# Idle products spaced 3, 3, 2, 2, 1, 2, and the last two steps' v rows gathered and used in two column halves

## The chip, the cores and the metric

The kernel runs on the 8 cores of one Trainium2 chip. Each core computes 64 of the 512 tokens from start to end and exchanges nothing with the others. The time is the device time of the slowest core in microseconds, median of three runs. The profile is that of one further execution, on its slowest core.

## The reference

One layer of a decoder over x (512 x 1024, float32): a mixer of retention and sliding-window attention is added to x, then the PEER experts, then a gated embedding. What matters here is the last two.

```
h = rmsnorm(x, g_ffn)
# top 16 of 128 x 128 experts for each of 8 heads, by product keys: expert[t, h, k], gate[t, h, k]
act = gelu(sum_d h[t, d] * emb_u[expert][d]) * gate
x  += sum over h, k of act * emb_v[expert]
x  += sigmoid(rmsnorm(x, g_ple) @ w_ple_gate) * (p @ w_ple_proj)
```

So each token reads 128 rows of emb_u and 128 of emb_v, 1024 floats each, by indices that are known only at run time.

## The kernel before, in words

A core's 64 tokens are two batches of 32 (`BATCHES`, `BT`). A partition holds one token and one quarter of the heads, so a *step* takes one expert for each of 128 (token, two-head group) pairs: 64 steps (`STEPS`), 32 for each batch. The table `uv` in memory holds the u and the v row of an expert side by side, 8 KB. For step j:

- GpSimd issues one indirect DMA (L991) that gathers 128 rows of 8 KB into `rows[j % 13]`, once the products of step j - 13 are done.
- VectorE multiplies the u half with the normed tokens and sums (`dot`, L1287), ScalarE takes the gelu (L1169), and VectorE writes `diag[j % 4]`, a 128 x 32 matrix that carries gelu times gate and folds the quarters of heads onto 32 tokens (`weigh`, L1295).
- TensorE multiplies `diag` with the v half, in four products of 256 columns (L1100). Product q goes to partitions 32q to 32q + 31 of the bank `Y[b]`, so that partition quarter q holds columns 256q to 256q + 255 of the 32 tokens. All steps of a batch accumulate in that bank.

The last two steps (`LAST = 2`) are gathered apart: the table seen as rows of 4 KB, first the two u halves, then the two v halves (L998), by indices in `row_idx` that VectorE computes (L1342, L1343). Their dots come before their diagonals, and TensorE waits for the v half by itself (L1096).

After the products of steps 56 to 61 TensorE runs idle products (`keep_awake`, L1066): three each time, 128 x 128 weights of zeros on 512 columns, into a bank that nobody reads. In the trace a product in float32 leaves two records. After step 60 come the 16 records of the embedding product of batch 1 (`embedding`, L1036).

After step 63, for batch 1:

- VectorE adds bank and residual into x2 in two blocks of 128 columns (`residual`, L1304); ScalarE squares each block and sums (`square`, L1131).
- TensorE transposes the two blocks (`turn_residual`, L1043), VectorE multiplies them with the gain into h3T (`keep_residual`, L1310). The first block makes the chunks 0, 2, 4, 6 of the 1024 columns, the second the odd ones.
- TensorE multiplies h3T with the gate weights (`gate_products`, which calls `batch_product`, L264) in two pieces of the output's columns, 192 and 64 of each quarter (`PIECES`). Between the even and the odd chunks of the first piece stands the product for the mean square (L1058).
- VectorE takes the inverse (`inverse`, L1316, L1318), ScalarE the root (L1136), loads the table of the sigmoid (L1137) and applies it to each piece (L1141), VectorE multiplies with the embedding and adds (`finish`, L1326, L1328), and SyncE stores each piece (L978).

Each engine runs its own stream in the order of the code; the order is written out by hand, and semaphores join the streams. So what stands earlier in a stream holds all that follows it.

Of the kernel before, what the change touches and what calls it, by code (L numbers as in the profile page):

```python
# [30 lines left out]
P = 128  # L31
# [873 lines left out]
def experts(nc, sem, psum, w, shared, uv, out):  # L905
# [3 lines left out]
    EMBED_AT = (BATCH_STEPS - 2, STEPS - 4)  # L909
    AWAKE_AT = range(STEPS - 8, STEPS - 2)  # L910
    AWAKE = 3
    LAST = 2
# [3 lines left out]
    with ExitStack() as ctx:  # L916
        def sb(name, shape, dt=F32):
# [17 lines left out]
        idx = sb("idx", [P, STEPS], U32)  # L935
        row_idx = sb("row_idx", [P, 2, LAST], U32)
        gate = sb("gate", [P, STEPS])
# [13 lines left out]
            sem(n) for n in ("panel_full", "q_kept", "qT_full", "qT_done", "sc_full", "sc_read"))  # L951
        last_u, last_v = ([sem(f"last_{x}_landed{i}") for i in range(LAST)] for x in "uv")
        row_idx_done = sem("row_idx_done")
# [27 lines left out]
        @block.gpsimd  # L981
        def _(pool):
            pool.iota(iota_i[:, :], pattern=[[1, FEW]], base=0, channel_multiplier=0).then_inc(iota_done, 1)
            for j in range(STEPS - LAST):
                if j % TOPK in HANDED_ON:
                    pool.wait_ge(idx_done, j // TOPK * len(HANDED_ON) + HANDED_ON.index(j % TOPK) + 1)
                if j == ROWS - len(w.free_late):
                    pool.wait_ge(panel_full, ROUNDS - 1)
                if j >= ROWS:
                    pool.wait_ge(y_done, j - ROWS + 1)  # L990
                pool.indirect_dma_start(rows[j % ROWS], None, uv, bass.IndirectOffsetOnAxis(idx[:, j:j + 1], 0))\  # L991
                    .then_inc(landed[j % ROWS], 16)
            pool.wait_ge(row_idx_done, 2)
            for k, sems in enumerate((last_u, last_v)):
                for i in range(LAST):
                    j = STEPS - LAST + i
                    pool.wait_ge(y_done, j - ROWS + 1)
                    pool.indirect_dma_start(rows[j % ROWS][:, k * D:(k + 1) * D], None, uv.rearrange("e (k d) -> (e k) d", k=2),  # L998
                                            bass.IndirectOffsetOnAxis(row_idx[:, k, i:i + 1], 0)).then_inc(sems[i], 16)

        @block.tensor
        def _(pe):
# [37 lines left out]
            def turn_residual(b):  # L1040
                for c, cols in enumerate(BLOCKS):
                    pe.wait_ge(x2_done, 2 * b + c + 1)
                    pe.transpose(X2T[c][:, 0:P], x2[:, b, cols], ident[:, :]).then_inc(x2T_full, 1)  # L1043

            def gate_products(b):
                for u in range(U_GATE, U_GATE + 4):
# [14 lines left out]

            def keep_awake():

                pe.wait_ge(zeros_set, 1)
                for n in range(AWAKE):
                    pe.matmul(IDLE[:, :], zeros[:, 0:P], zeros, start=True, stop=True)  # L1066
# [5 lines left out]
            for r in range(1, ROUNDS):  # L1072
# [3 lines left out]
                if g:  # L1076
# [3 lines left out]
                    .then_inc(panel_full, 1)  # L1080
            for j in range(STEPS):
                for r in range(1, ROUNDS):
                    if j == BEGIN[r]:
                        turn_queries(r)
                    if j == BEGIN[r] + 1:
                        scores(r)
                if j == COPY_AT:
                    copy(1)
                if j == BATCH_STEPS + 1:
                    turn_residual(0)  # L1090
                if j == BATCH_STEPS + 3:
                    gate_products(0)

                pe.wait_ge(diag_done, j + 1)
                if j >= STEPS - LAST:
                    pe.wait_ge(last_v[j - STEPS + LAST], 16)  # L1096
                b, first, last_step = j // BATCH_STEPS, j % BATCH_STEPS == 0, (j + 1) % BATCH_STEPS == 0
                for q in range(QUARTERS):
                    at = D + q * QW
                    last = pe.matmul(Y[b][quarter(q), 0:QW], diag[j % 4][:, :], rows[j % ROWS][:, at:at + QW],  # L1100
                                     start=first, stop=last_step)
                last.then_inc(y_done, 1)
                if j in EMBED_AT:
                    embedding(EMBED_AT.index(j))
                if j in AWAKE_AT:
                    keep_awake()
            turn_residual(1)
            gate_products(1)

        @block.scalar  # L1110
        def _(act):
# [59 lines left out]
            keep_embedding(1)  # L1171
            square(1)
            sigmoids(1)

        @block.vector
        def _(dve):
# [153 lines left out]
            for j in range(STEPS):  # L1330
# [7 lines left out]
                if j == BEGIN[-1] + 2:  # L1338

                    last = idx[:, STEPS - LAST:STEPS]  # L1340
                    dve.wait_ge(idx_done, len(HANDED_ON) * ROUNDS)
                    dve.tensor_scalar(row_idx[:, 0, :], last, 1, None, ALU.logical_shift_left).then_inc(row_idx_done, 1)  # L1342
                    dve.tensor_scalar(row_idx[:, 1, :], last, 1, 1, ALU.logical_shift_left, ALU.bitwise_or)\  # L1343
                       .then_inc(row_idx_done, 1)
                    dve.memset(zeros, 0.0).then_inc(zeros_set, 1)
# [12 lines left out]
            for j in range(STEPS - LAST, STEPS):  # L1358
                weigh(j)
            for stage in (residual, keep_residual, inverse, finish):  # L1360
                stage(1)

# [82 lines left out]
```

## Time and profile before

| | |
|---|---|
| median of three runs | 322.67 us (322.45 to 323.51) |
| the profiled execution, whole time | 323.83 us |
| its span, slowest core (core 2) | 322.0 us |
| spans of the eight cores | 318.5 to 322.0 us |
| TensorE busy | 210.1 us, 65% |
| VectorE busy | 189.2 us, 59% |
| ScalarE busy | 78.6 us, 24% |
| moved by DMA | 100.45 MB, 312 GB/s over the span |

The span is the time from a core's first to its last instruction; the whole time of the execution is 1.8 us more. The DMA engines are busy nearly throughout, up to about 305 us, and the last 13 us move nearly nothing. TensorE's granted clock is given as a share of full speed: 1.00 is 2.4 GHz, 0.50 is 1.2 GHz. It is 0.50 through most of the expert steps and 1.00 at the end.

### The profile page before, as it was taken

The page shows a single profiled execution, that of the slowest core. Times are in us where ns is not written, and L with a number is a line of the kernel's source. Part 1 is how long each engine was busy: PE and PEld are TensorE (multiplying, and loading weights), DVE is VectorE, ACT ScalarE, POOL GpSimd, SP SyncE. Part 2 cuts the span into 40 slices and gives each one's busy share as a digit, 9 for nine tenths or more (in the row PEclk, how much of TensorE's full clock was granted, in tenths as well). Part 3 has the DMA queues.
Part 4 walks back from the last instruction along what each step waited for, and adds up shares of the span by engine and source line. Part 5 has one row for each costly group of instructions (what it writes and reads, how often), then busy time and mean ns, then how long its engine had stood idle before and what let it go on. Part 6 is the DMA issues. An engine that isn't in the chain of part 4 may idle for free.

```text
span 322.0 us, 4774 instructions; the slowest of 8 cores (318.5 to 322.0 us)
## 1 busy us (share of the span) xinstructions
PE 210.1 (65%) x1846; PEld 110.5 (34%) x1846; DVE 189.2 (59%) x524; ACT 78.6 (24%) x174; POOL 84.2 (26%) x77
## 2 busy tenths in 40 slices
PE   8999998999997582156406644066744333439995
PEld 3688875788544250011100411012300000003334
DVE  2475894610215909888888577868285546545532
ACT  3474318542113021211121211212510000000033
POOL 0000040500001707068305542033256434300000
PEclk9999999999999998555555765555865555557999
DMA  6999999999998999999999999999999999999910
GB/s 127 317 326 303 317 343 337 334 342 338 336 338 301 332 302 336 343 340 339 347 338 336 342 340 346 311 337 347 328 308 350 312 339 337 337 347 336 324 49 18
DMA packets 16583, 100.45 MB, mean 312 GB/s; under 512 B 2480, under 2 KB 3760, under 8 KB 5040
## 3 DMA queue, kind: packets, MB, share of 16 engines
q0 software_dynamic: 9504, 67.11, 61.8%
q1 hardware_dynamic: 7056, 33.03, 31.3%
q8 instruction: 15, 0.25, 0.3%
q14 instruction: 8, 0.07, 0.1%
HBM read 99.87 MB, written 0.26 MB: 311 GB/s over the span
## 4 chain that ended last, share of the span: by engine, by line
DMA 29%; DVE 20%; PE 14%; issue 4%; ACT 2%; DVEq 0%; POOLq 0%
DMA rows<-uv,idx 21%; DMA w_raw<-uv,idx 8%; PE bank L1066 6%; DVE w_raw L1287 3%; PE bank L1100 3%; PE bank L264 3%; DVE rows L1287 2%; DVE few_hit L1244 2%; ACT gelu L1169 1%; DVE diag L1295 1%; DVE top_i L1223 1%; DVE top_i L1258 1%; DVE rest L1251 1%; DVE top_s L1255 1%; DVE pos L1267 1%
## 5 line engine op out<-in xcount | busy, mean ns | idle before, releaser
L1100 PE MATMUL bank<-w_raw,diag 128*32 128x256 f32 x352 | 42.3, 571 | 79.3 <-DVE diag L1295 79.3
L991 POOL DMA_INDIRECT w_raw<-uv,idx x42 | 47.2, 1124 | 80.5 <-PE bank L1100 60.0
L1287 DVE SCALAR_TENSOR_TENSOR w_raw<-w_raw,h 128x1024 f32<-128x1024 f32 x44 | 53.8, 1223 | 16.8 <-DMA w_raw<-uv,idx 16.4
L1100 PEld LDWEIGHTS bank<-w_raw,diag 128*32 128x32 f32 x352 | 8.5, 131 | 109.9 <-DVE diag L1295 107.1
L1169 ACT ACTIVATE gelu<-dots 128x1 f32<-128x1 f32 x64 | 13.0, 203 | 125.4 <-DVE w_raw L1287 83.3
L1295 DVE TENSOR_SCALAR diag<-fold,gelu,gate 128x32 f32<-128x32 f32 x64 | 24.6, 385 | 26.1 <-ACT gelu L1169 26.0
L1100 PE MATMUL bank<-rows,diag 128*32 128x256 f32 x160 | 19.8, 585 | 17.8 <-DVE diag L1295 17.8
L1287 DVE SCALAR_TENSOR_TENSOR rows<-rows,h 128x1024 f32<-128x1024 f32 x20 | 24.4, 1220 | 10.2 <-DMA rows<-uv,idx 10.2
L991 POOL DMA_INDIRECT rows<-uv,idx x20 | 22.4, 1122 | 19.6 <-PE bank L1100 17.2
L1066 PE MATMUL bank<-few_hit 128*128 128x512 f32 x36 | 18.4, 652 | 0.0
L478 PE MATMUL bank<-w_hi,hT 128*128 128x512 f32 x64 | 17.9, 391 | 0.4 <-ACT w_hi L183 0.4
L216 PE MATMUL bank<-w_hi,hT 128*128 128x512 f32 (+1 forms) x48 | 17.1, 370 | 1.1 <-ACT w_hi L197 1.1
L217 PE MATMUL bank<-w_hi,hT 128*128 128x512 f32 (+1 forms) x48 | 16.5, 356 | 0.0
L264 PE MATMUL bank<-w_raw,ownT 128*32 128x256 f32 x160 | 13.0, 382 | 5.1 <-DVE ownT L277 3.5
L1100 PEld LDWEIGHTS bank<-rows,diag 128*32 128x32 f32 x160 | 3.9, 134 | 33.6 <-DVE diag L1295 31.4
L478 PEld LDWEIGHTS bank<-w_hi,hT 128*128 128x128 f32 x64 | 11.9, 188 | 3.6 <-issue 1.2
L220 PE MATMUL bank<-w_lo,hT 128*128 128x512 f32 (+1 forms) x48 | 11.0, 357 | 0.2 <-DVE w_lo L203 0.2
L235 PE MATMUL bank<-w_raw,ownT 128*64 128x256 f32 x96 | 10.8, 381 | 0.0
L478 PE MATMUL bank<-w_lo,hT 128*128 128x512 f32 x32 | 10.5, 390 | 0.0
L216 PEld LDWEIGHTS bank<-w_hi,hT 128*128 128x128 f32 x48 | 9.1, 189 | 3.3 <-ACT w_hi L197 1.4
L771 DVE SCALAR_TENSOR_TENSOR hT<-space,gcol,hT 128x512 fp32r<-128x512 f32 x8 | 5.6, 748 | 7.8 <-ACT hT L644 7.8
L1066 PEld LDWEIGHTS bank<-few_hit 128*128 128x128 f32 x36 | 6.9, 206 | 9.4 <-issue 9.4
(206 smaller groups left out, 322.7 us busy)
## 6 DMA issues: line engine op xcount, KB each, us to landing
w_raw<-wts SPq DMA_DIRECT2D x19, 1024.0 KB, 21.0
over_tokens<-wts SPq DMA_DIRECT2D x4, 1024.0 KB, 18.5
over_hi<-wts SPq DMA_DIRECT2D x2, 1024.0 KB, 17.4
space<-xT_win SPq DMA_DIRECT2D x2, 512.0 KB, 7.3
w_raw<-wts SPq DMA_DIRECT2D x2, 512.0 KB, 9.8
space<-xT_win SPq DMA_DIRECT2D x1, 1024.0 KB, 14.0
kq<-wts SPq DMA_DIRECT2D x1, 1024.0 KB, 12.3
over_lo<-wts SPq DMA_DIRECT2D x1, 1024.0 KB, 22.8
```

What stands on the lines that cost most here:

```text
L216: pe.matmul(out, ah, bh, start=(start and n == 0), stop=False)
L217: pe.matmul(out, al, bh, start=False, stop=False)
L220: last = pe.matmul(out, ah, bl, start=False, stop=(stop and n == many - 1))
L235: last = pe.matmul(out[half(n), 0:HB], a[:, h * HC + c, :], w.place[u0 + h][:, c * BANK + n * HB:c * BANK + (n + 1) * HB], start=(h + c == ...
L264: last = pe.matmul(out[quarter(q), 0:cols.stop - cols.start], aT[:, k, :], unit(q // 2, k // HC)[:, at + cols.start:at + cols.stop], start ...
L478: last = pe.matmul(kv_bank(b)[:, :], x[:, k, tokens(b)], high[k // HC][:, at], start=(k == 0 and x is hT_hi and high is w.hi), stop=(k == ...
L991: pool.indirect_dma_start(rows[j % ROWS], None, uv, bass.IndirectOffsetOnAxis(idx[:, j:j + 1], 0))\
L1066: pe.matmul(IDLE[:, :], zeros[:, 0:P], zeros, start=True, stop=True)
L1100: last = pe.matmul(Y[b][quarter(q), 0:QW], diag[j % 4][:, :], rows[j % ROWS][:, at:at + QW], start=first, stop=last_step)
L1169: act.activation(gelu[:, j:j + 1], dots[:, j:j + 1], ACT.Gelu).then_inc(gelu_done, 1)
L1287: dve.scalar_tensor_tensor(out=u, in0=u, scalar=1.0, in1=h2[j // BATCH_STEPS][:, :], op0=ALU.mult, op1=ALU.mult, accum_out=dots[:, j:j + 1 ...
L1295: dve.tensor_scalar(diag[j % 4][:, :], fold[:, 0:BT], gelu[:, j:j + 1], gate[:, j:j + 1], ALU.mult, ALU.mult).then_inc(diag_done, 1)
```

## The change

`AWAKE` becomes a table of steps: three idle products after steps 56 and 57, two after 58 and 59, one after 60 and two after 61. The table `uv` is seen as rows of 2 KB for the v parts of the last two steps; GpSimd gathers u, then the left halves of v, then the right halves, each with its own semaphore. The last two steps leave the loop of TensorE. In their place stand, in this order: the left output products of both steps (two quarters each), the left transposes, the gate products of the first piece on the left chunks (0 to 3), then the right output products, the right transposes, the second piece on the left chunks, the mean square (one product, as ScalarE now sums a whole row of a half at once), and both pieces on the right chunks. VectorE's and ScalarE's work goes by halves of partitions in the same way.

```diff
-    AWAKE_AT = range(STEPS - 8, STEPS - 2)
-    AWAKE = 3
+    AWAKE = {STEPS - 8: 3, STEPS - 7: 3, STEPS - 6: 2, STEPS - 5: 2, STEPS - 4: 1, STEPS - 3: 2}
...
-            pool.wait_ge(row_idx_done, 2)
-            for k, sems in enumerate((last_u, last_v)):
+            pool.wait_ge(row_idx_done, 3)
+            for k, sems in enumerate((last_u, *last_v)):
+                at = slice(0, D) if k == 0 else slice(D + (k - 1) * D // 2, D + k * D // 2)
                 for i in range(LAST):
                     j = STEPS - LAST + i
                     pool.wait_ge(y_done, j - ROWS + 1)
-                    pool.indirect_dma_start(rows[j % ROWS][:, k * D:(k + 1) * D], None, uv.rearrange("e (k d) -> (e k) d", k=2),
+                    pool.indirect_dma_start(rows[j % ROWS][:, at], None,
+                                            uv.rearrange("e (k d) -> (e k) d", k=2 if k == 0 else 4),
                                             bass.IndirectOffsetOnAxis(row_idx[:, k, i:i + 1], 0)).then_inc(sems[i], 16)
...
+            def last_outputs(side):
+
+                for i in range(LAST):
+                    j = STEPS - LAST + i
+                    pe.wait_ge(diag_done, j + 1)
+                    pe.wait_ge(last_v[side][i], 16)
+                    for q in (2 * side, 2 * side + 1):
+                        at = D + q * QW
+                        last = pe.matmul(Y[1][quarter(q), 0:QW], diag[j % 4][:, :], rows[j % ROWS][:, at:at + QW],
+                                         start=False, stop=(j == STEPS - 1))
+                last.then_inc(last_y_done, 1)
+
+            def turn_last(side):
+                for c, cols in enumerate(BLOCKS):
+                    pe.wait_ge(x2_done, 2 + 2 * side + c + 1)
+                    pe.transpose(X2T[c][:, half(side)], x2[half(side), 1, cols], ident[half(side), half(side)])\
+                      .then_inc(x2T_full, 1)
+
+            def last_gate(i, side):
+                cols, chunks = PIECES[1][i], range(side * HC, (side + 1) * HC)
+                if i == 0:
+                    pe.wait_ge(h3T_done, 2 + 2 * (side + 1))
+                return batch_product(pe, GATE_BANKS[i], h3T[:, :, batch(1)], lambda panel, h: w.place[U_GATE + 2 * panel + h],
+                                     chunks, (0, KC - 1), cols)
+
+            def last_mean_square():
+                pe.wait_ge(sq3_done, 4)
+                pe.matmul(MS[:, 0:1], fold[:, :], sq3[:, 1, 0:1], start=True, stop=True).then_inc(ms3_full, 1)
...
-            turn_residual(1)
-            gate_products(1)
+            last_outputs(0)
+            turn_last(0)
+            last_gate(0, 0)
+            last_outputs(1)
+            turn_last(1)
+            last_gate(1, 0)
+            last_mean_square()
+            last_gate(0, 1).then_inc(gate_full, 1)
+            last_gate(1, 1).then_inc(gate_full, 1)
...
-            square(1)
+            for side in range(2):
+                act.wait_ge(x2_done, 2 + 2 * (side + 1))
+                act.activation(squares[1][half(side), :], x2[half(side), 1, :], ACT.Square, scale=float(D) ** -0.5,
+                               accum_out=sq3[half(side), 1, 0:1]).then_inc(sq3_done, 1)
...
-                    dve.tensor_scalar(row_idx[:, 1, :], last, 1, 1, ALU.logical_shift_left, ALU.bitwise_or)\
-                       .then_inc(row_idx_done, 1)
+                    for n in range(2):
+                        dve.tensor_scalar(row_idx[:, 1 + n, :], last, 2, 2 + n, ALU.logical_shift_left, ALU.bitwise_or)\
+                           .then_inc(row_idx_done, 1)
...
-            for stage in (residual, keep_residual, inverse, finish):
-                stage(1)
+            for side in range(2):
+                dve.wait_ge(last_y_done, side + 1)
+                for cols in BLOCKS:
+                    dve.tensor_tensor(x2[half(side), 1, cols], Y[1][half(side), cols], x1[half(side), 1, cols], ALU.add)\
+                       .then_inc(x2_done, 1)
+                for c in range(2):
+                    ks = slice(side * HC + c, (side + 1) * HC, 2)
+                    dve.wait_ge(x2T_full, 2 + 2 * side + c + 1)
+                    dve.tensor_tensor(h3T[:, ks, batch(1)], X2T[c][:, half(side)].rearrange("p (q t) -> p q t", q=2),
+                                      gcol[:, 2, ks].unsqueeze(2).broadcast_to([P, 2, BT]), ALU.mult)\
+                       .then_inc(h3T_done, 1)
+            inverse(1)
+            finish(1)
```

## Rows read from the trace of the kernel before

**Rows 1.** The spans of the cores: us, mean granted TensorE clock.

```profile
core 2: 322.0 us, clock 0.762
```

**Rows 2.** The chain that ended last, core 2: start us, us, what.

```profile
289.39 1.08 PE bank L1100 x8
...
294.63 0.57 PE bank L1100 x8
295.20 2.77 PE bank L1066 x6
...
305.23 0.86 PE bank L1036 x16
...
312.20 1.05 PE bank L1100 x16
...
313.27 0.30 DVE x L1304
```

**Rows 3.** Order of time, core 2: start, us, instructions, idle time before and its end.

```profile
301.13 0.30 DVE L1295 TENSOR_SCALAR diag<-fold,gelu,gate 128x32 f32<-128x32 f32 x1 [0.27 <-ACT gelu L1169]
...
304.36 0.30 DVE L1295 TENSOR_SCALAR diag<-fold,gelu,gate 128x32 f32<-128x32 f32 x1 [0.27 <-ACT gelu L1169]
...
306.13 1.22 DVE L1287 SCALAR_TENSOR_TENSOR w_raw<-w_raw,h 128x1024 f32<-128x1024 f32 x1
...
307.28 0.65 DVE L1295 TENSOR_SCALAR diag<-fold,gelu,gate 128x32 f32<-128x32 f32 x2
...
308.91 0.38 ACT L1126 ACTIVATE own<-bank 128x256 f32<-128x256 f32 x1
```

**Rows 4.** The gathers with row_idx, core 2.

```profile
L998 POOL DMA_INDIRECT w_raw<-uv,row_idx x4: 937/1300/1740, 269.9 to 275.5; - x4
...
DMA to landing us min/median/max: 33.1/33.4/35.0
```

**Rows 5.** Busy time by stretch, core 2; last three: granted clock, DMA share, GB/s.

```profile
307.00:307.50 0.50, 0.50 (x3) 0.26 (x2) 0.50 (x3) 0.11 (x1) 0.00 (x0) 1.00 0.40 164
...
320.60:321.40 0.80, 0.00 (x0) 0.00 (x0) 0.00 (x0) 0.00 (x0) 0.00 (x0) 1.00 0.54 152
```

**Rows 6.** The chain that ended last, core 1.

```profile
309.81 1.05 PE bank L1100 x16
```

**Rows 7.** Order of time after the last products, core 2.

```profile
313.27 0.49 DVE L1304 TENSOR_TENSOR x<-bank,x 128x128 f32<-128x128 f32 x2 [5.34 <-PE bank L1100]
...
313.62 0.53 PE L1043 MATMUL bank<-ident,x 128*128 128x128 f32 x2 [0.42 <-DVE x L1304]
...
314.42 1.51 PE L264 MATMUL bank<-over_tokens,ownT 128*32 128x192 f32 x32 [0.28 <-DVE ownT L1310]
315.86 0.61 PE L1058 MATMUL bank<-sq,fold 128*128 128x1 f32 x4
...
316.50 0.16 DVE L1316 TENSOR_SCALAR ms<-bank 128x1 f32<-128x1 f32 x1 [2.03 <-PE bank L1058]
...
318.41 0.77 ACT L1141 ACTIVATE h<-bank,rstd 128x192 f32<-128x192 f32 x2
```

**Rows 8.** Products on two column tiles, early in the kernel.

```profile
33.55 3.65 PE L235 MATMUL bank<-w_raw,ownT 128*64 128x256 f32 x32
```

**Rows 9.** Groups by shape, 311.5 to 322 us, core 2: busy us, mean ns, idle.

```profile
L264 PE MATMUL bank<-over_tokens,ownT 128*32 128x64 f32 x64 | 1.1, 219 | 0.0
```

**Rows 10.** The row indices: duration ns, start us.

```profile
L1343 DVE TENSOR_SCALAR row_idx<-idx x1: 160/160/160, 208.4 to 208.4; 128x2 uint32<-128x2 uint32 x1
```

**Rows 11.** Busy time by stretch, core 2: PE first, granted clock third from last.

```profile
230.00:235.00 5.00, 1.86 (x32) 0.64 (x24) 2.24 (x7) 3.02 (x5) 1.20 (x2) 1.00 1.00 305
235.00:240.00 5.00, 2.80 (x24) 0.56 (x24) 4.42 (x9) 0.41 (x2) 3.00 (x3) 0.52 0.98 308
...
312.00:316.00 4.00, 3.31 (x53) 1.96 (x52) 0.98 (x4) 0.69 (x4) 0.00 (x0) 1.00 0.00 0
```

**Rows 12.** Gate products of batch 0, before the clock rose.

```profile
224.72 3.64 PE L264 MATMUL bank<-over_tokens,ownT 128*32 128x256 f32 x32
```

More of the change, by code:

```diff
@@ L935, in experts @@
         idx = sb("idx", [P, STEPS], U32)
-        row_idx = sb("row_idx", [P, 2, LAST], U32)
+        row_idx = sb("row_idx", [P, 3, LAST], U32)
         gate = sb("gate", [P, STEPS])
@@ L951, in experts @@
             sem(n) for n in ("panel_full", "q_kept", "qT_full", "qT_done", "sc_full", "sc_read"))
-        last_u, last_v = ([sem(f"last_{x}_landed{i}") for i in range(LAST)] for x in "uv")
+        last_u, *last_v = ([sem(f"last_{x}_landed{i}") for i in range(LAST)] for x in ("u", "v_left", "v_right"))
+        last_y_done = sem("last_y_done")
         row_idx_done = sem("row_idx_done")
@@ L1060, in gate_products, with keep_awake @@
                     last.then_inc(gate_full, 1)
-            def keep_awake():
+            def keep_awake(products):
                 pe.wait_ge(zeros_set, 1)
-                for n in range(AWAKE):
+                for n in range(products):
                     pe.matmul(IDLE[:, :], zeros[:, 0:P], zeros, start=True, stop=True)
@@ L1080, in _ @@
                     .then_inc(panel_full, 1)
-            for j in range(STEPS):
+            for j in range(STEPS - LAST):
                 for r in range(1, ROUNDS):
@@ L1094, in _ @@
                 pe.wait_ge(diag_done, j + 1)
-                if j >= STEPS - LAST:
-                    pe.wait_ge(last_v[j - STEPS + LAST], 16)
-                b, first, last_step = j // BATCH_STEPS, j % BATCH_STEPS == 0, (j + 1) % BATCH_STEPS == 0
+                b, first, last_step = j // BATCH_STEPS, j % BATCH_STEPS == 0, j == BATCH_STEPS - 1
                 for q in range(QUARTERS):
@@ L1104, in _ @@
                     embedding(EMBED_AT.index(j))
-                if j in AWAKE_AT:
-                    keep_awake()
-            turn_residual(1)
-            gate_products(1)
+                if j in AWAKE:
+                    keep_awake(AWAKE[j])
+            last_outputs(0)
[7 more added lines that the diff above has]
+            last_gate(1, 1).then_inc(gate_full, 1)
         @block.scalar
```

## The prediction

> **What bounds the kernel now.** I read the spans of the cores first, then the chain that ended last, then the order of time of the last 40 us, and last the DMA. Core 2 ends last, at 322.0 us [rows 1]; all the working below is on core 2, and the others are compared with it at the end of the sum.
>
> The reader is to see in the chain [rows 2] that from 289.39 us to the end of the last output products at 313.25 there is nothing but TensorE: y products of line 1100 and the idle products of line 1066 take turns, and nothing that they wait for appears between them. A step costs 0.57 + 2.77 = 3.34 us on TensorE. (The chain puts a start behind the last end, 0.07 us later than the order of time does; the times below are those of the latter, 294.56, 297.90, 312.13.) The rows of the other engines [rows 3] say that TensorE is late: the diagonals of steps 62 and 63 are ready at 307.28 + 0.65 = 307.93, and their products start at 312.2. So 4.2 us of idle products stand before the last two steps.
>
> The gathers do not hold them either. The last of the four gathers with row_idx is issued at 275.5, and landing takes at least 33.1 us, which is 308.6 [rows 4]; from 307.0 to 307.5 the DMA share is already down to 0.40 [rows 5]. Data complete at 308.6, diagonals at 307.93, products at 312.13: the idle products set the end. Core 1 has the same chain, with its last products at 309.81 [rows 6], and in the other cores the blocks follow one another in the same way.
>
> Behind the products come 8.8 us (313.20 to 322.0) that no engine fills: residual, transposes, gate products, the mean square, its inverse and root, a table load, the sigmoid, two VectorE pairs and the store [rows 7].
>
> **Part 1, the spacing.** The idle products fall from 18 to 3+3+2+2+1+2 = 13. At full clock three of them take 2.77 us, so one is 0.923 us. Steps 56 and 57 keep three, so nothing changes up to the products of step 58 at 294.56 + 3.34 = 297.90, and the clock rises as before, inside the first group. Then: step 59 at 297.90 + 0.57 + 1.85 = 300.32; step 60 at 302.74 (its diagonal is ready at 301.43 [rows 3]); the embedding products (0.86) and one idle product put step 61 at 305.09 (diagonal at 304.36 + 0.30 = 304.66); two idle products after it end at 307.51. That is 5 x 0.923 = 4.6 us ahead of 312.13, and none of it is lost to a wait until then. What is late next is the diagonal of step 62, 307.6, and that of 63, 307.93, which depend on the u halves, the dots and the gelus. The left v halves are no later: the dot of step 63 ran at 306.13 without a wait for its u half, the four half gathers move in order, and from 306.1 to 308.6 both v rows land, so both left halves are there at about 307.4.
>
> **Part 2, the output products in two halves.** One side is two steps of two quarters. Is that half the price? The row of line 1100 has four quarters beside one another: 8 records in 0.57 us, 70 ns each. Line 235 has the same 256 columns with only two column tiles: 32 records in 3.65 us, 114 ns each, at full clock [rows 8]. So a side of 8 records costs 0.91 us by the two-tile row and 0.5 by half of the four-tile row; I take 0.91, because the shape is that of two tiles. Both sides together then cost some 1.9 us where 1.05 stands now. The left side: step 62 from 307.65 to 308.1, step 63 to 308.6.
>
> **Part 3, the left chain, which now stands ahead of the right products on TensorE.** Before, from the end of the products to the first gate product is 314.42 - 313.20 = 1.22 us. Now the gate waits for both transposed blocks, not one; the second block's addition ends 0.2 us after the first (0.49 for the pair, 0.30 for the first [rows 2, 3]), and both multiplications are of half the columns, so some 0.1 us more, 1.3: 309.9. Then last_gate(0, left), 16 products of 192 columns: the same count as now, 1.51 us [rows 7]: 311.4. The right output products are queued behind this. Their data came at 308.6, so they stand 2.9 us behind their data, and the halved gather buys nothing: right side 0.91 us, end R = 312.35.
>
> **Part 4, the right chain.** Additions 0.49 us, transposes and multiplications as on the left; the last transpose ends about R + 0.9. Then last_gate(1, left), 32 records of 64 columns, half of the 1.1 us that 64 records take [rows 9], ends near R + 1.5; by then ScalarE's square of the right half (0.4 + 0.19 us after the second addition, R + 1.2) is there. The mean square is one product instead of two (now 0.61 us for both with a 0.64 us way to VectorE; I take 0.35), so VectorE starts its inverse at R + 1.85 = 314.2. Now it starts it at 316.50, which is 3.3 us after the products. From there on nothing changes: inverse, root, table load, sigmoid, pairs, store, 322.0 - 316.50 = 5.5 us [rows 7]. The remaining gate products, 1.4 + 0.55 us, run from R + 1.8 and end near 316.2, and the first sigmoid starts 1.91 us after the inverse, at 316.1, so they are covered by the table load, as now.
>
> **What is hidden.** The gathers of 2 KB rows: two more indirect DMAs on GpSimd, 0.94 to 1.74 us each, behind the one issued at 275.5; they would be issued by about 280 and the queue reaches them after 306. Nothing else is queued on GpSimd. What a 2 KB row costs no row shows alone. With 4 KB rows the tail moves 164 GB/s at a share of 0.40, 410 at a full one; the store, rows of 768 and 256 bytes, 152 at 0.54, 281 at a full one [rows 5]. The 1.05 MB of v thus take 2.56 us at best and 3.73 at worst, 0 to 1.2 more, the upper end with the right half at 309.8, still 1.6 us before the right products; I take 0.1. The third row of indices is one more VectorE operation of 0.16 us [rows 10] at 208, a hundred us ahead of the end; what it could delay by is smaller than the 0.43 us that the diagonal of step 61 will be early. ScalarE's copy of the embedding ends at 309.29 [rows 3], just as the left additions end, and its square is wanted only at R + 1.5. If that cover were gone it would cost 0.1.
>
> **The sum.** End = 314.2 + 5.5 = 319.7, against 322.0: -2.3 us. In parts: -4.6 for five idle products; +2.3 for what follows (0.14 until the diagonal of step 62 is there; the two sides 1.9 for 1.07; the left wait and gate, 2.8, ahead of the right side; and 1.45 back, because 1.85 us stand between the products and the inverse where 3.3 stood). Core 1 is bound by TensorE in the same way [rows 6] and gains the same. The profiled execution took 323.83 us in all, 1.8 around its span of 322.0, so it would take 321.5; the median of the three runs is 322.67, 1.2 below that execution, and the same 2.3 off it give **320.4 us**.
>
> **Rivals.** *The sides are cheap.* If two quarters really cost half of four, and the left gate takes less than its row, each side saves 0.4: 319.5. For it: only half the records; against it: the 114 ns of line 235.
>
> *The turns between kinds of product cost.* TensorE changes between 32-column products, transposes of 64 rows and back four times more. Each such change now shows 0.28 us (ahead of the gate products) to 0.42 us (ahead of the transposes) of idle time of the array [rows 7], part of which is already in my 1.3. Four more at 0.3 make +1.2: 321.6. The Trainium skill, "TensorEngine Tiling (Array Packing)", Key Properties, says that changing the tiling mode, not only the tile, drains TensorE; by that rule this rival gains. The trace agrees as far as the idle times go but can't part a drain from a semaphore.
>
> *The clock falls (slower).* With fewer idle products and two more waits TensorE has gaps at 308.6 and 312.4. The granted clock fell at 235 after a stretch of 5 us with 1.86 us of PE work in it [rows 11]. If it fell before the left products, these steps would go at 1.08 us in place of 0.57 (at 289.39 and 294.63 [rows 2]): two sides +1.7; the left gate at 1.2 GHz, where 32 records of 256 columns took 3.64 us [rows 12], so some 2.7 of 192, +1.2; the narrow gate +0.5; and the rest of the gate would end after the table load, +0.6. Together +4.0, so -2.3 + 4.0 = +1.7: 324.4. It decides from a loss of clock before about 310; later than R it costs 1.1 and the change stays a gain. Against it: in the new tail some two thirds of the time is work, and now 3.31 of the 4 us from 312 are [rows 11], all at full clock.
>
> *The change's second half does nothing.* If the right products could run at their data, the split would gain; in this order they can't, and that is my forecast, not a rival. The opposite, that landing bounds: in a core whose v rows landed after 312.2, the idle products cost nothing now, the right products would start at their data, and only the 1.45 us of the right chain, less 0.4 for its side, would be gained: 321.6. Core 2 has them at 308.6; it needs 3.6 us more.
>
> **How the numbers follow.** Forecast (319.8 to 321.2) 0.52; cheap sides 0.13; turns between kinds, or small waits that add to 1 us or more, 0.18; landing or a shifted stream 0.07; clock 0.10. About 0.3% (1 us) is what can be told from no change. Faster means below 321.7: 0.52 + 0.13 + half of the third and most of the fourth, 0.77. Within: 0.13. Slower: the clock, 0.10. The range reaches down past the cheap sides with a DMA stream that happens to end earlier, 319.0, and up over the turns to 322.5.
>
> **What would show it.** Right: no idle products between about 307.5 and the left products; line 1100's kind of product on two quarters at some 0.9 us a side; the right side starting right behind 16 gate products and not at its data; one inverse 1.8 to 1.9 us after the right side; PE clock 1.0 up to the last gate product. Wrong: the left side waits for a v half beyond 308; the gate is still running when the table load ends; a clock of 0.5 after 308.

## The result, and the profile after

The changed kernel takes 320.53 us (median of 7 runs, 319.62 to 322.64), the kernel before 323.51 over its seven runs beside it. On this chip a die is at times slowed as a whole, whatever the kernel; the ratios and the counts of runs below leave such runs out, and where a reading rests on single cores it is from a die that was not slowed. The ratio is 0.994, 95% interval 0.9913 to 0.9967, so the changed kernel is 1.1 to 2.8 us faster. The profiled execution of after took 322.64 us with a span of 320.4 (core 1), against 323.83 and 322.0.

The chain that ended last, core 1 of after (start us, us, what), answers [rows 2]:

```profile
295.26 0.57 PE bank L1129 x8
295.83 2.77 PE bank L1097 x6
...
299.17 1.91 PE bank L1097 x4
...
305.00 1.06 PE bank L1097 x2
...
306.62 1.91 PE bank L1097 x4
308.54 1.01 PE bank L1055 x8
...
310.70 1.51 PE bank L264 x32
312.21 0.89 PE bank L1055 x8
...
313.47 0.48 PE bank L1062 x2
313.94 0.58 PE bank L264 x32
314.53 0.31 PE bank L1074 x2
314.84 1.93 PE bank L264 x64
...
316.78 0.43 ACT h L1177
```

L1129 are the products of the common steps, L1097 the idle ones, L1055 the output products by halves, L264 the gate products, L1062 the transposes, L1074 the mean square. From the products of step 57 to those of the last two steps are 308.54 - 295.26 = 13.28 us; before they were 312.20 - 294.63 = 17.57 [rows 2]. From there to the end of the span are 11.86 us; before 9.80. So 4.29 us were won by the spacing and 2.06 paid behind it, 2.2 net. The two spans lie only 1.6 us apart, and the missing 0.6 us is the clock's. The products of step 56 start 0.61 us earlier in this core (288.78 against 289.39), but the first group of idle products takes 1.24 us more, since the clock rises at its very end, at about 295.1, and in the kernel before inside it, at about 293.1. First this core, then core 2 of before (the chain, then the stretches with the granted clock third from last):

```profile
289.86 5.40 PE bank L1097 x6
294.00:295.00 1.00, 1.00 (x2) 0.00 (x0) 0.73 (x3) 0.20 (x1) 0.00 (x0) 0.50 0.98 311
```

```profile
290.47 4.16 PE bank L1066 x6
293.00:294.00 1.00, 1.00 (x3) 0.44 (x2) 0.71 (x1) 0.00 (x0) 0.00 (x0) 0.88 1.09 328
```

In the other seven cores of the changed kernel the clock rises between 287.7 and 291.9, and they end at 314.4 to 317.5: the slowest core is the one whose clock rose last. Whether its late clock made it the slowest, or both come of something else, isn't shown.

The order of time of the same stretch (start, us, engine, ..., idle before and who ended it) answers [rows 3] and [rows 7]:

```profile
307.88 0.65 DVE L1334 TENSOR_SCALAR diag<-fold,gelu,gate 128x32 f32<-128x32 f32 x2
...
309.57 0.48 DVE L1403 TENSOR_TENSOR x<-bank,x 64x128 f32<-64x128 f32 x2 [1.04 <-PE bank L1055]
...
313.12 0.50 DVE L1403 TENSOR_TENSOR x<-bank,x 64x128 f32<-64x128 f32 x2 [2.47 <-PE bank L1055]
...
314.88 0.16 DVE L1355 TENSOR_SCALAR ms<-bank 128x1 f32<-128x1 f32 x1 [0.67 <-PE bank L1074]
...
315.49 1.28 ACT L1173 ACT_TABLE_LOAD   x1
```

The reader is to see three things. The first diagonal is ready at about 308.2 and the second at 308.53; by the chain the idle products end at 308.53 and the output products start there, so TensorE is 0.3 us late for the first, where it was 4.5, and meets the second. VectorE stands idle for 2.47 us before the right additions: it waits for products that stand behind the left gate in TensorE's stream. And the inverse starts 1.8 us after the right side, where it was 3.3.

The stretches of the same core (PE first; the last three are granted clock, DMA share, GB/s) answer [rows 5, 11]:

```profile
308.00:310.00 2.00, 1.61 (x11) 0.47 (x9) 0.90 (x4) 1.86 (x3) 0.00 (x0) 1.00 0.02 6
310.00:312.00 2.00, 1.68 (x34) 1.23 (x36) 0.48 (x3) 0.51 (x2) 0.00 (x0) 1.00 0.00 0
312.00:314.00 2.00, 1.60 (x26) 0.75 (x20) 0.73 (x4) 0.35 (x2) 0.00 (x0) 1.00 0.03 8
```

The transfers are over long before the right products start at 312.2, and the clock holds at 1.00 through the new tail.

### The profile page after: what moved, and what is told of

Same layout as the page of the kernel before. It is cut to its first block, busy times and chain, and to the rows that moved or that the text cites. A ratio compares the mean times of both kernels' runs of the same rounds, so it can differ in the third digit from the quotient of the medians.

```text
span 320.4 us, 4761 instructions; the slowest of 8 cores (314.4 to 320.4 us)
## 1 busy us (share of the span) xinstructions
PE 208.6 (65%) x1836; PEld 109.4 (34%) x1836; DVE 190.5 (59%) x529; ACT 78.7 (25%) x174; POOL 88.5 (28%) x79
## 4 chain that ended last, share of the span: by engine, by line
DMA 28%; DVE 20%; PE 14%; issue 4%; ACT 2%; another core or an unknown queue 1%; DVEq 0%; POOLq 0%
DMA rows<-uv,idx 21%; DMA w_raw<-uv,idx 7%; PE bank L1097 5%; PE bank L264 5%; DVE w_raw L1326 3%; PE bank L1129 3%; DVE few_hit L1283 2%; DVE rows L1326 2%; ACT gelu L1205 1%; DVE diag L1334 1%; DVE top_i L1262 1%; DVE top_i L1297 1%; DVE top_s L1294 1%; DVE rest L1290 1%
## 5 line engine op out<-in xcount | busy, mean ns | idle before, releaser
L1129 PE MATMUL bank<-w_raw,diag 128*32 128x256 f32 x336 | 42.2, 592 | 79.3 <-DVE diag L1334 78.1
L1129 PEld LDWEIGHTS bank<-w_raw,diag 128*32 128x32 f32 x336 | 8.2, 134 | 110.0 <-DVE diag L1334 105.7
L1334 DVE TENSOR_SCALAR diag<-fold,gelu,gate 128x32 f32<-128x32 f32 x64 | 25.3, 396 | 23.8 <-ACT gelu L1205 23.8
L1129 PE MATMUL bank<-rows,diag 128*32 128x256 f32 x160 | 19.5, 576 | 17.7 <-DVE diag L1334 17.1
L991 POOL DMA_INDIRECT rows<-uv,idx x20 | 23.8, 1190 | 18.7 <-PE bank L1129 16.5
L264 PE MATMUL bank<-w_raw,ownT 128*32 128x256 f32 x160 | 13.9, 451 | 4.8 <-DVE ownT L277 4.8
L1129 PEld LDWEIGHTS bank<-rows,diag 128*32 128x32 f32 x160 | 3.9, 132 | 33.8 <-DVE diag L1334 30.0
L1097 PE MATMUL bank<-few_hit 128*128 128x512 f32 x26 | 15.4, 726 | 0.0
L478 PEld LDWEIGHTS bank<-w_hi,hT 128*128 128x128 f32 x64 | 11.9, 188 | 4.4 <-issue 2.0
L1157 ACT ACTIVATE expd<-best,negb 128x16 f32<-128x16 f32 x4 | 1.2, 307 | 36.9 <-DVE negb L1309 31.1
L264 PEld LDWEIGHTS bank<-w_raw,ownT 128*32 128x32 f32 x160 | 6.6, 127 | 10.4 <-DVE ownT L277 5.3
```

Of the source, the lines that this page charges most:

```text
L264: last = pe.matmul(out[quarter(q), 0:cols.stop - cols.start], aT[:, k, :], unit(q // 2, k // HC)[:, at + cols.start:at + cols.stop], start ...
L478: last = pe.matmul(kv_bank(b)[:, :], x[:, k, tokens(b)], high[k // HC][:, at], start=(k == 0 and x is hT_hi and high is w.hi), stop=(k == ...
L1334: dve.tensor_scalar(diag[j % 4][:, :], fold[:, 0:BT], gelu[:, j:j + 1], gate[:, j:j + 1], ALU.mult, ALU.mult).then_inc(diag_done, 1)
```

## The experiments

Each ratio is to the kernel before, run in the same set, with its 95% interval. There are three sets, each on one chip: in the first the two parts alone, the order inside the split and the small rows; in the second fewer and no idle products, the changed kernel again and the early mean square; in the third the early mean square and the spacing again, one idle product more, and the split in the best order. In the first and third set two ratios can be told apart to about 0.4% (1.3 us).

**The two parts alone.** First the spacing without the split:

```diff
-    AWAKE_AT = range(STEPS - 8, STEPS - 2)
-    AWAKE = 3
+    AWAKE = {STEPS - 8: 3, STEPS - 7: 3, STEPS - 6: 2, STEPS - 5: 2, STEPS - 4: 1, STEPS - 3: 2}
...
```

> The kernel before with the new table of idle products (3, 3, 2, 2, 1, 2) and nothing else. Theory (TensorE's lateness sets the end, the split is a price): the last products start some 4.3 us earlier where TensorE alone binds, 3.6 where the v rows of the last step (308.6 in core 2 of before) bind; the tail behind them stays at 9.8 us; so 3.6 to 4.3 us below before, ratio 0.987 to 0.989, and about 2 us below the whole change. Rival 1 (the split earns something on the slow core): no faster than the whole change, ratio 0.994 or above. Rival 2 (idle products keep the clock): the clock of the tail falls to 0.5 in some core and the time is above before.

Measured: 0.9867 (0.9835 to 0.9899). Then the split without the spacing:

```diff
-    AWAKE = {STEPS - 8: 3, STEPS - 7: 3, STEPS - 6: 2, STEPS - 5: 2, STEPS - 4: 1, STEPS - 3: 2}
+    AWAKE = {j: 3 for j in range(STEPS - 8, STEPS - 2)}
```

> The whole change, but three idle products after each of the six steps as before. Theory: the left side starts where the last products started before, and from there to the end are 11.9 us instead of 9.8: 2.1 us slower than before, ratio 1.006 to 1.007. Rival (the split is what gained, by its overlap): at or below before, ratio 1.000 or less.

Measured: 1.0069 (1.004 to 1.0098). The two ratios multiply to 0.9935, the 0.994 of the whole change. The spacing is worth some 4 us and the split costs some 2. Nothing says that one works through the other, though an effect of the two together of up to about 1.5 us would not be seen.

In the spacing alone the slowest core is bound by the landing. The chain of its core 0 starts from the landing of the row of step 61:

```profile
269.10 37.43 DMA w_raw<-uv,idx
...
309.05 1.91 PE bank L1065 x4
310.96 0.58 PE bank L1099 x8
...
311.64 0.67 PE bank L1099 x8
```

Step 62 goes right behind the idle products, and its diagonal was ready only just before. Step 63 goes a tenth of a microsecond later, at the landing of its v row (311.5, its gather is shown under the small rows), and 9.5 us from its start the span ends. There is nothing more in fewer idle products for this core.

**The order inside the split.** The right output products ahead of the left transposes and the left gate:

```diff
             last_outputs(0)
+            last_outputs(1)
             turn_last(0)
             last_gate(0, 0)
-            last_outputs(1)
```

> The whole change, but TensorE's right output products stand ahead of the left transposes and the left gate products. Theory (the right side waits in TensorE's stream, not for data): both sides start back to back, the right transposes follow the left gate at once, and the inverse comes about 1 us earlier; 0.8 to 1.2 us below the whole change, ratio to before about 0.990 to 0.991. Rival (the right half lands late and the left gate covers it): equal to the whole change or slower, with TensorE idle before the right products.

Measured: 0.9886 (0.9851 to 0.9921), beside 0.9867 for the spacing alone in the same set and 0.994 for the whole change in another: the cost of the split is nearly gone. That is some 1.7 us, more than the 0.8 to 1.2 expected, but known to 1.4 us only. The chain of core 5 says why:

```profile
311.60 1.01 PE bank L1055 x16
```

Both sides together, 16 records, take 1.01 us. In the changed kernel one side of 8 records takes 1.01 or 0.89. A side alone uses two of the four column tiles, and the records show that the second side runs beside the first: in the first 0.2 us four of them are under way here, and two in the changed kernel (core 5 of this kernel, then core 1 of the changed one; line 1055 alone).

```profile
311.50:311.70 0.20, 0.17 (x4) 0.17 (x8) 1.00 0.00 0
```

```profile
308.40:308.60 0.20, 0.13 (x2) 0.13 (x4) 1.00 0.00 0
```

I had priced the two sides at 1.9 us in any order. But 1.01 us holds where everything is there when the products start, as in core 5, whose diagonals were ready at 310.6. In core 7 TensorE came before the second diagonal and before the last right half, which was issued at 280.1 and landed 30.9 us later, at 311.0:

```profile
310.00 1.74 PE L1055 MATMUL bank<-w_raw,diag 128*32 128x256 f32 x16 [0.17 <-DVE diag L1334]
...
311.08 0.17 PEld L1055 LDWEIGHTS bank<-w_raw,diag 128*32 128x32 f32 x4 [0.44 <-issue]
```

The weights of the last four records are loaded a tenth of a microsecond behind that landing, and both sides take 1.74 us. So the rival (the right half lands late) falls for the slow core 5, where TensorE never waited, and is partly true in a core that is on time: there the landing is the next bound.

**The small rows alone.** The new spacing, whole products, but the v rows gathered as two rows of 2 KB:

```diff
-            for k, sems in enumerate((last_u, last_v)):
+            for k, sems in enumerate((last_u, last_v, last_v)):
...
-                    pe.wait_ge(last_v[j - STEPS + LAST], 16)
+                    pe.wait_ge(last_v[j - STEPS + LAST], 32)
...
```

> The kernel with the new spacing alone, in which the v rows of the last two steps are gathered as two rows of 2 KB each (left halves, then right halves), while the products wait for both halves and are made whole. Theory: two more gathers and 256 more rows of 2 KB cost 0.1 to 0.2 us in the landing and nothing in GpSimd: within 0.2 us of the spacing alone. Rival (small rows move at the rate of the store, 281 against 410 GB/s): 1.2 us above the spacing alone.

Measured: 0.9882 (0.9849 to 0.9914) beside 0.9867 for the spacing alone in the same set: 0.5 us apart, within the interval of either. The ratios alone could hide a price of 1.2 us. The landings are firmer. Whole rows, core 0 of the spacing alone: the gather of the second u half, then that of the second v half (start us, then time to landing). Then the same for halves, core 5 of this kernel: the second u half and the last of the four v gathers.

```profile
L997 POOL DMA_INDIRECT w_raw<-uv,row_idx x1: 1763/1763/1763, 274.7 to 274.7; - x1
...
DMA to landing us min/median/max: 34.3/34.3/34.3
...
L997 POOL DMA_INDIRECT w_raw<-uv,row_idx x1: 1686/1686/1686, 278.0 to 278.0; - x1
...
DMA to landing us min/median/max: 33.5/33.5/33.5
```

```profile
L998 POOL DMA_INDIRECT w_raw<-uv,row_idx x1: 1693/1693/1693, 273.7 to 273.7; - x1
...
DMA to landing us min/median/max: 35.3/35.3/35.3
...
L998 POOL DMA_INDIRECT w_raw<-uv,row_idx x1: 1668/1668/1668, 279.9 to 279.9; - x1
...
DMA to landing us min/median/max: 31.6/31.6/31.6
```

The u halves are complete at 309.0 in both, and all of v at 311.5 in both: 2.5 us for the 1.05 MB, in two gathers or in four. The two further issues stand in the 30 us that the queue is behind. The packets fit this. First the spacing alone, then this kernel:

```profile
DMA packets 16582, 100.44 MB, mean 313 GB/s; under 512 B 2480, under 2 KB 3760, under 8 KB 5040
```

```profile
DMA packets 16614, 100.44 MB, mean 313 GB/s; under 512 B 2512, under 2 KB 3792, under 8 KB 5072
```

There are 256 more rows but only 32 more packets, and all 32 are under 512 B. So two rows of 2 KB are counted as one packet, and the data move in as many packets as before.

**Idle products and the clock.** Still fewer idle products, then none (the kernel with the spacing's code):

```diff
-    AWAKE = {STEPS - 8: 3, STEPS - 7: 3, STEPS - 6: 2, STEPS - 5: 2, STEPS - 4: 1, STEPS - 3: 2}
+    AWAKE = {STEPS - 8: 3, STEPS - 7: 3, STEPS - 6: 1, STEPS - 5: 1}
```

> The spacing alone with still fewer idle products: 3, 3, 1, 1 after steps 56 to 59 and none after 60 and 61. Theory (after the new spacing the landing and the diagonals bind, not TensorE): the same as the spacing alone, ratio 0.986 to 0.989, if the clock stays at 1.00 up to the gate products. Rival (idle products hold the clock): the granted clock falls to 0.5 near the last products, and the tail is 2.5 to 3.5 us longer: ratio 0.995 to 0.998.

```diff
-    AWAKE = {STEPS - 8: 3, STEPS - 7: 3, STEPS - 6: 2, STEPS - 5: 2, STEPS - 4: 1, STEPS - 3: 2}
+    AWAKE = {}
```

> The kernel before without any idle product. Prices the clock of the tail: with 0.50 throughout, the last products take 2.0 us for 1.05 and the gate products up to the first piece 5.5 for 2.9, so some 3.3 us above the spacing alone, which is 0.5 to 1 us below before, ratio 0.997 to 1.000. Rival (the clock is worth nothing here, or rises by itself): as the spacing alone, 0.987.

Fewer: 0.9962 (0.9779 to 1.0144), from two runs; none: one run, 320.73 us, beside two of before, 322.92 and 325.6. So few runs tell little. By single cores of all runs of that set (32 to 48 cores of each kernel), the median span is 319.5 us for before, 319.1 for fewer, 318.5 for none, and 317.6 for the changed kernel (below). The clock speaks in the traces. Core 5 of the kernel with fewer:

```profile
299.00:302.00 3.00, 1.50 (x24) 0.68 (x24) 1.36 (x3) 0.04 (x1) 0.00 (x0) 1.00 1.01 336
302.00:305.00 3.00, 0.64 (x8) 0.16 (x8) 2.80 (x6) 0.55 (x3) 0.00 (x0) 0.92 0.66 254
305.00:308.00 3.00, 2.49 (x18) 0.75 (x18) 0.79 (x3) 2.03 (x6) 0.00 (x0) 0.50 0.03 12
```

TensorE works 1.50 and then 0.64 of 3 us, the clock falls to 0.50 just ahead of the last products, and these and the gate pay for it, as the order of time of that core shows:

```profile
305.05 2.22 PE L1099 MATMUL bank<-w_raw,diag 128*32 128x256 f32 x16 [1.86 <-DVE diag L1294]
...
308.62 2.79 PE L264 MATMUL bank<-over_tokens,ownT 128*32 128x192 f32 x32 [0.26 <-DVE ownT L1309]
```

In the kernel before, core 2, the same output products take half of that:

```profile
312.13 1.07 PE L1100 MATMUL bank<-w_raw,diag 128*32 128x256 f32 x16
```

2.22 us for 1.07, and 2.79 for 1.51 [rows 7]: 2.4 us, just under the 2.5 to 3.5 of the rival in this run's expectation. This is the slower rival of the prediction at its real place. At 8 idle products the clock falls in all eight cores, in core 4 to 7 between 302.7 and 307.1. At 13 it falls in none of the changed kernel's traces before the gate is done, but it does in single cores of three other kernels with the same 13: one of the small rows, two of the early mean square and one of the split in the best order (both below).

With no idle product the clock is not at 0.50 throughout, as the expectation had it. It rises by itself, in core 3 to 1.00 from 312 on, while the gate products run; in core 7, the slowest, it is 0.50 up to 316. So this run does not price the clock. It does price the kernel before, as far as so few runs can: 18 idle products, placed so that TensorE was 4 us late, earned less than they cost, since with none at all the median core is 1.0 us faster.

**The changed kernel beside them.**

> The changed kernel itself beside the others on one chip: ratio 0.994 as before, 1.6 to 2.4 us above the spacing alone. If the split earned its 2 us back on another chip, it would be equal to the spacing alone.

No ratio can be given for its eight runs. By single cores the median span is 317.6 us against 319.5 of before, 1.9 us, the size found in the first measurement. The spacing alone was not in this set, so the expected distance to it was not measured; the early mean square, which was, has 315.5.

**The mean square ahead of the gate.** Spacing alone, with one square over 256 columns and its product before the gate products:

```diff
...
+                if b == 1:
+                    pe.wait_ge(sq3_done, 3)
+                    pe.matmul(MS[:, 0:1], fold[:, :], sq3[:, 1, 0:1], start=True, stop=True).then_inc(ms3_full, 1)
                 for i, cols in enumerate(PIECES[b]):
...
-            square(1)
+            act.wait_ge(x2_done, 4)
+            act.activation(squares[1][:, :], x2[:, 1, :], ACT.Square, scale=float(D) ** -0.5,
+                           accum_out=sq3[:, 1, 0:1]).then_inc(sq3_done, 1)
```

> The spacing alone, with whole gathers and whole output products, and in batch 1 one square over the 256 columns and one mean-square product ahead of the gate products instead of between them. Theory: the inverse comes off the path (it starts some 1.6 us after the products instead of 3.3), the first sigmoid then waits for its own gate piece: 0.6 to 0.8 us below the spacing alone, ratio to before about 0.985. Rival (the table load ends last anyway, or the square in one piece is late): equal to the spacing alone, 0.987.

Measured: 0.9843, but with an interval of 0.9761 to 0.9925. So it was run again beside the spacing alone:

> Spacing, whole products, early mean square, again, beside the spacing alone: ratio to before 0.984 to 0.986 and 0.3 to 0.8 us below the spacing alone. If the fallen clock in late cores takes the gain back, level with it.

> The spacing alone again, as the common level of this call: ratio 0.986 to 0.989.

Measured: 0.9881 (0.9852 to 0.9911) and 0.9879 (0.9854 to 0.9904). The early mean square brings nothing to the slowest core that can be seen. Over all cores its median span is 315.5 us against 316.1, so most cores gain about what was expected. One thing that can take it back showed in its first trace. Core 1, slowest there at 318.2 us, has these stretches:

```profile
304.00:306.00 2.00, 0.80 (x9) 0.16 (x8) 1.23 (x4) 1.23 (x2) 0.00 (x0) 1.00 0.09 37
306.00:308.00 2.00, 1.38 (x11) 0.63 (x11) 0.90 (x4) 1.15 (x4) 0.00 (x0) 0.79 0.00 0
308.00:310.00 2.00, 2.00 (x22) 1.38 (x26) 0.43 (x3) 1.07 (x2) 0.00 (x0) 0.50 0.03 8
```

TensorE waits 0.83 us for the diagonal of step 62 and 0.43 us for the last v row, and the gate products, all 128 records, take 6.41 us:

```profile
306.06 0.64 PE L1102 MATMUL bank<-w_raw,diag 128*32 128x256 f32 x8 [0.43 <-DMA w_raw<-uv,row_idx]
...
308.41 6.41 PE L264 MATMUL bank<-over_tokens,ownT 128*32 128x192 f32 x128
```

Core 3 of the same execution waits as long (0.76 and 0.44 us) for a row that landed at the same time (305.9), and keeps its clock:

```profile
304.00:306.00 2.00, 0.84 (x9) 0.16 (x8) 1.21 (x4) 1.25 (x2) 0.00 (x0) 1.00 0.10 41
...
308.19 3.70 PE L264 MATMUL bank<-over_tokens,ownT 128*32 128x192 f32 x128
```

So a core in which TensorE stands in these waits can lose its clock and pay 2.7 us, and the same waits need not cost it: what decides between the two isn't shown. It is not lateness of the core: the gate products of core 1 start ahead of those of core 0 (309.19), which take 3.70 us. In the trace of the second run of this kernel, of one execution, no core lost the clock before its gate products were done, so how often it happens, and whether it alone levels the two kernels, isn't shown; the cores of that execution lie between 312.6 and 316.2 us, a scatter larger than the gain.

**One idle product in that wait.** The early mean square with `STEPS - 2: 1` added to the table.

> Spacing, whole products and the early mean square, with one more idle product between the products of step 62 and 63. Theory (the clock falls in the late cores, where TensorE waits for the landing): where the last v row lands late the product stands in a wait of 1.1 us and costs nothing, and the gate products there take 3.7 us and not 5.4 to 6.4, so 1 to 1.5 us below the early mean square alone; where TensorE is not waiting it costs 0.9. Rival (the slowest core is not one that lost its clock): 0.5 to 1 us above.

Measured: 0.988 (0.9852 to 0.9908), level with the other two. Neither a gain nor the loss of 0.5 to 1 us is seen, nor are they excluded. The idea behind it, that the clock falls in the late cores, was not what the trace of core 1 and core 3 shows.

**The split in the best order I know.** Both output sides, both transposes, mean square, then the gate. VectorE adds both sides before it turns to the transposes, and the right transposes wait for h3T:

```diff
...
+                    if side:
+                        pe.wait_ge(h3T_done, 2 + c + 1)
...
             last_outputs(0)
-            turn_last(0)
-            last_gate(0, 0)
             last_outputs(1)
+            turn_last(0)
             turn_last(1)
-            last_gate(1, 0)
             last_mean_square()
+            last_gate(0, 0)
             last_gate(0, 1).then_inc(gate_full, 1)
+            last_gate(1, 0)
             last_gate(1, 1).then_inc(gate_full, 1)
...
+            for side in range(2):
                 for c in range(2):
```

> The whole change (new spacing, halved v rows and halved products) with TensorE's order: both output sides, both transposes, the mean square, then all gate products; VectorE adds both sides before it turns to the transposes. Theory (halving costs two-tile products and gives back at most the overlap with the landing): 1 to 2.5 us below the whole change, and level with the early mean square of whole products or up to 0.8 above it. Rival (halves pay once the order is right): below the early mean square by over 0.5.

Measured: 0.9871 (0.9843 to 0.9898), beside 0.9881 and 0.9879 of whole products in the same set: level with them, and some 2.2 us below the 0.994 of the whole change, both as expected. The rival, over 0.5 us below whole products, isn't seen, though a gain of that size could hide in the intervals. Halving costs nothing that can be seen once the two sides stand together, and it pays nothing either. In the trace of this kernel core 0's last right half landed at 305.9 (issued at 274.2, 31.6 us) and the right products ended at 306.6, so there the landing is the bound. Its slowest core, core 5, lost its clock after both sides were done, and its gate products took 5.38 us for 3.70:

```profile
312.05 5.38 PE L264 MATMUL bank<-over_tokens,ownT 128*32 128x192 f32 x128
...
314.00:316.00 2.00, 2.00 (x31) 1.30 (x24) 0.00 (x0) 0.06 (x1) 0.00 (x0) 0.50 0.00 0
```

The four kernels of this set, all with the new spacing, lie within 0.1% of one another and 0.6 to 0.7% below the 0.994 that the changed kernel had in its own.

## Why the prediction was right, and which of its steps were not

The mechanism held in both signs: TensorE's lateness set the end, five idle products less took it away, and the split cost about half of it; the two parts run alone show both. The forecast difference of -2.3 us stands against about -1.9 by the ratio and -2.2 between step 57 and the end in the two profiled cores. That the time itself, 320.4, lies 0.13 from the measured 320.53 is closer than the runs scatter (319.62 to 322.64), and so partly luck. By terms:

- *The spacing*, -4.6 forecast and 0.14 of it given back to a wait for the diagonal: 4.29 measured, with no such wait. A group of two idle products takes 1.91 us, not 1.85, and a single one 1.06, not 0.92. A third of the group of three was too low a price, since each group has a part of its own; the four shorter groups missed by 0.3 together.
- *The clock rises as before, inside the first group*: not in the slowest core, where it rose at the end of that group, 1.24 us of idle products later. The forecast took the same core for both kernels.
- *What is late next*, the diagonal of step 62: nearly. It was ready at about 308.2, and the longer idle groups held TensorE up to 308.53, when that of step 63 was ready too.
- *A side at 0.91 us by the row of line 235*: 1.01 and 0.89, together 1.90. Half of the four-tile row would have been 0.5. The two tiles of line 235 are 64 columns wide and fill the array, those of a side are 32 wide and fill half of it; that both cost 111 to 126 ns a record is as if the number of tiles counted and not their width, which no run here tests. But the rule I made of it, that both sides cost 1.9, is true in the order of this change only; back to back, with all operands there, they take 1.01.
- *The left wait*, 1.3: 310.70 - 309.55 = 1.15. A shorter first transpose (0.28 us for 0.34) and a shorter pause before the gate (0.04 for 0.14) outweigh what the wait for the second block adds (0.43 for 0.30).
- *The left gate*, 1.51: 1.51.
- *R to the inverse*, 1.85: about 1.8. *The inverse to the end*, 5.5: 320.4 - 314.88 = 5.5.
- *The first sigmoid covered by the table load*: only just. The load ends at 316.77 and the gate's last products at the same time, and the chain goes through the gate. A gate that still runs when the load ends was one of the signs of being wrong; it is met to the hundredth and costs nothing.
- *The split*, +2.3 for all that follows: 2.06, and +0.69% (some 2.2 us) by itself.
- *The halved gather hides* and *buys nothing*: yes; the right products started 3.7 us after the last diagonal and with the transfers over, and the four half gathers of v took the same 2.5 us as two whole ones.

Of the rivals, the turns between kinds of product did not come. The wait from the left products to the gate is 1.15 us where it was 1.22, with a change to transposes and back in either, and on the right side the narrow gate products follow the transposes without a pause (313.47 + 0.48, then 313.94). The Trainium skill ("TensorEngine Tiling (Array Packing)", Key Properties) has the rule that a change of mode drains TensorE. It may hold, but no cost of it beyond the waits on VectorE shows here. The clock stayed up to the end of the gate in the changed kernel; that it fell in all cores with 8 idle products, and in single ones with 13 in other kernels, shows that it was the right thing to fear. The cheap sides did not come in this order.

## What to carry to other kernels

Work that only keeps an engine awake has a place where it is free, the wait for something else, and is a price everywhere else: read from the trace when the next real operands are ready, and stop the idle work there, but not so early that the engine stands and its clock falls just ahead of the dense part. The cores reach that place at different times, so look at all of them and not at the slowest alone. When a product is cut in halves, look at which tiles of the array the halves use and what stands between them in the stream: two halves back to back ran beside one another at the price of one where their operands were there, apart they cost it twice. And a transfer cut in two can pay only if the consumer of the first part leaves the engine free when the second part lands; here not even the order that allowed it brought a gain that can be seen.

## What the runs showed of the hardware

At full clock eight records on two column tiles take 0.89 to 1.01 us, and sixteen, eight on two tiles and then eight on the other two, 1.01 us when all their operands are there: an array half filled is filled by the next products in the stream, though they follow all of the first side's. Gathers of 2 KB rows, 31 to 34 us after their issue in a queue that is full, land as fast as gathers of 4 KB rows, 1.05 MB in 2.5 us, and the trace counts two such rows as one packet. TensorE's clock rose in the changed kernel's eight cores between 287.7 and 295.1 us, and the three idle products of the first group took 5.40 us where it rose at their end, for 2.77 at full clock. And a core whose TensorE stands in its last waits can lose the clock there, 1.2 for 2.4 GHz, which turned gate products of 3.70 us into 6.41, while another core with the same waits kept it.
